# Sliding-window attention: the softmax sums divide the output tile instead of the probabilities

## The chip, the cores and the metric

The kernel runs on one core of a Trainium2 chip. The metric is device time in microseconds (us) of that core for one execution, lower being better. The engines named below are TensorE (PE in the profile, with its weight loads as PEld), VectorE (DVE), ScalarE (ACT), GpSimd (POOL) and SyncE (SP), which issues the transfers from HBM. PS is the PSUM memory with its eight banks of 128x512 float32, every other tile name is SBUF.

## The reference, cut

The program computes two transformer-like blocks one behind the other, for 512 tokens of width 1024. The change touches one part of it, the local (sliding-window) attention of the last layer of the second block: 16 query heads of width 64, four key/value heads, a window of 128 tokens, and a learned sink value per head that joins the softmax sum.

```python
def mixer_c(hn, pos, w_qkv, b_qkv, sinks, w_o, b_o):
    ...
    def block(args):                                   # 128 queries against 256 keys
        ...
        sc = jnp.einsum('btkgd,bskd->bkgts', qj, kj) * scale
        sc = jnp.where(valid, sc, -jnp.inf)
        m = jnp.maximum(jnp.max(sc, -1), sink)
        pr = jnp.exp(sc - m[..., None])
        den = jnp.sum(pr, -1) + jnp.exp(sink - m)
        pr = pr / den[..., None]
        return jnp.einsum('bkgts,bskd->btkgd', pr, vj)

    o = lax.map(block, (jnp.arange(nb), q))
    o = jnp.moveaxis(o, 0, 1).reshape(b, s, C_Q)
    return o.astype(hn.dtype) @ w_o + b_o
```

## The kernel before

**The whole program.** Activations lie with features on the partitions and tokens along the free axis. Each product with a weight is done as three matmuls, high part by high part and the two cross terms, so every float32 operand is split into a high half (HH, AH, WH) and a low half (HL, AL, WL). Weights arrive in panels of four 128x128 blocks: SyncE loads RAW, ScalarE copies it to WH, GpSimd subtracts to get WL.

**The order.** `PLAN` is one list of steps, written out by hand where it matters (`ORDER`, five pieces; the last one, `ORDER[4]`, holds the local attention). Each engine runs through the same list and issues its own part of each step. `LATE` shifts a step to a later or earlier place in the list for one engine alone, by the number given there. An engine executes its instructions strictly in that order and waits at semaphores (`e.wait_ge`), whose names are made by `up` where a result is finished and by `at` where it is wanted. PSUM banks are handed out in the order of the plan (`lend`, `bank`): a new tile takes the bank whose last user stands earliest in the plan, and TensorE waits until that user is through.

**The local attention.** The 16 heads are handled as eight pairs u = 0..7, and each pair in two halves n = 2u and 2u + 1 of 256 tokens. The steps are:

- `sl`, `sq`, `sr` (pair u): the query projection (24 wide matmuls), its scaling and bias, and its rotary embedding on VectorE, with a product on GpSimd.
- `ss` (half n): TensorE writes scores to two banks; VectorE scales and masks them into `s_p(n)`, a 128x1024 tile in AR or ACC, and takes row maxima; ScalarE takes four exponentials of 128x256 with running sums. The mark for their end is `s_exp`.
- `sx` (half n): VectorE adds the sink term to the four sums, takes four reciprocals per partition, and multiplies the whole 128x1024 tile by them. The mark for the end is `s_p`.
- `st` (half n, q = 0 or 1): TensorE transposes four 128x128 pieces of `s_p(n)` into a bank (helper `turned`, line 822), ScalarE copies that bank into `s_pt(u)`.
- `sp` (pair u): 28 small matmuls of the turned probabilities with the values into bank `swa_lo`; ScalarE copies the bank to the high half AH.
- `sc` (pair u): VectorE subtracts AH from the bank to get the low half AL.
- `o_open` (k = 0..7) and `to`: the output projection; row k of it (nine wide matmuls) needs AH and AL of pair k. These rows, and two tiles `pf` of another projection, are spread between the steps of the late pairs.

Helpers: `mm` is line 754 on TensorE, `tt` line 1377, `ts` line 1380 and `stt` line 1383 on VectorE, `act` line 2170 on ScalarE, `tt` on GpSimd line 2558. The reciprocal of `sx` is line 2143.

Of the kernel before, what the change touches and what calls it, by code (L numbers as in the profile page):

```python
# [11 lines left out]
ACT = mybir.ActivationFunctionType  # L12
# [400 lines left out]
def between(a, b):  # L413
# [102 lines left out]
        ("to", "nco", 7), ("fac", "nco"), ("x", "nco"), ("pf", 1, 1), ("grow", "nco", 0), ("grow", "nco", 1), ("bc", "nco"), ("pf", 1, 2),  # L516
        ("grow", "nco", 2), ("pf", 1, 3), ("hp", "nf1", 0), ("grow", "nco", 3), ("hp", "nf1", 1), ("u_open", 1, 0), ("grow", "nco", 4),
        ("u_open", 1, 1), ("hp", "nf1", 2), ("grow", "nco", 5), ("hp", "nf1", 3), ("u_open", 1, 2), ("hp", "nf1", 4), ("grow", "nco", 6),
        ("u_open", 1, 3), ("u_open", 1, 4), ("hp", "nf1", 5), ("u_open", 1, 5), ("grow", "nco", 7),
    ]  # L520
# [21 lines left out]
        ("d_sm", 1, 3): -2, ("d_sm", 2, 3): -2, ("d_sm", 3, 3): -2, ("d_sm", 5, 3): -2, ("d_sm", 6, 3): -2, ("d_sm", 7, 3): -2, ("g", 0, 0): 2,  # L542
# [5 lines left out]
    },  # L548
# [37 lines left out]
def program(nc, x_in, mem_in, p_in, pos1, pos2, lam_in, vec_in, cst_in, dm_in, wst, out, total, dry=False):  # L586
    blocks = []
    with ExitStack() as ctx:
# [22 lines left out]
        at = marks.at  # L611
# [122 lines left out]
        def tensor(e):  # L734
            def up(name, *i):
                return marks.up("pe", name, *i)
# [103 lines left out]
            for marks.step, (kind, *i) in enumerate(PLAN):  # L840
# [503 lines left out]
                elif kind == "st":  # L1344
                    n, q = i
                    e.wait_ge(*at("s_p", n))
                    turned(("s_turned", n, q), ("st", n, q), lambda t: s_p(n)[:, 2 * q + t // 2, 128 * (t % 2):128 * (t % 2) + 128])
                elif kind == "sp":
                    u = i[0]
                    o, pt = bank("swa_lo", u), s_pt(u)  # L1350
                    e.wait_ge(*at("s_turned", 2 * u + 1, 1))
                    if u == 0:
                        e.wait_ge(*at("sv", 3))
                    for q in range(4):
                        for kk in range(2):
                            for f in range(2):
                                g = 2 * (u // 4) + f
                                if q or kk:
                                    z = mm(o[64 * f:64 * f + 64, 128 * q:128 * q + 128], s_v[:, q - 1 + kk, 64 * g:64 * g + 64],
                                           pt[:, q, 128 * (2 * f + kk):128 * (2 * f + kk) + 128], kk == 0 or q == 0, kk == 1)  # L1360
                    z.then_inc(*up("mm", "sp", u))
            started.append(-(-len(blocks) // PT))

# [4 lines left out]
            "p i (f c) -> p (i f) c", f=2)  # L1368
        s_pt = lambda u: AR[:, 16:20, :] if u % 2 == 0 else ACC[:, 4:8, :]


        def vector(e):
# [85 lines left out]
            for marks.step, _, (kind, *i) in turns("vector"):  # L1458
# [678 lines left out]
                elif kind == "sx":  # L2137
# [4 lines left out]
                    e.wait_ge(*at("s_sum", n))  # L2142
                    e.reciprocal(st[:, 5, :], st[:, 5, :]).then_inc(*up("s_rec", n))
                    e.wait_ge(*at("s_rec", n))
                    tt(s_p(n), s_p(n), st[:, 5, :].unsqueeze(2).to_broadcast([128, 4, 256]), MUL).then_inc(*up("s_p", n))
                elif kind == "sc":
# [13 lines left out]
        def scalar(e):  # L2160
# [23 lines left out]
            for marks.step, s, (kind, *i) in turns("scalar"):  # L2184
# [362 lines left out]
                elif kind == "sp":  # L2547
                    u = i[0]
                    e.wait_ge(*at("mm", "sp", u))
                    act(AH[:, u, :], psum("swa_lo", u), ACT.Copy).then_inc(*up("swa_hi", u))  # L2550
# [240 lines left out]
```

## Time and profile before

| | us |
|---|---|
| the three runs timed | 3183.73, 3188.48, 3486.16 |
| their median | 3188.48 |
| the profiled execution's own time | 3188.79 |
| its span, first to last instruction | 3187.0 |

The profile's own execution is one of the usual ones: its time lies 0.3 us from the median, and its span 1.8 us below its time. Its page names the busy time of each engine, and the trace behind it gives each instruction's start, duration, and what ended the idle time before it. In the rows, `xN` is a count of instructions, a bracket `[0.95 <-DVE AR L1377]` is idle time of that engine before the row and the instruction whose end released it, and PEclk is the share of TensorE's full clock that was granted (1.0 is 2.4 GHz, half of it 1.2 GHz).

### The profile page before, as it was taken

The page shows a single profiled execution, that of the slowest core. Times are in us where ns is not written, and L with a number is a line of the kernel's source. Part 1 is how long each engine was busy: PE and PEld are TensorE (multiplying, and loading weights), DVE is VectorE, ACT ScalarE, POOL GpSimd, SP SyncE. Part 2 cuts the span into 40 slices and gives each one's busy share as a digit, 9 for nine tenths or more (in the row PEclk, how much of TensorE's full clock was granted, in tenths as well). Part 3 has the DMA queues.
Part 4 walks back from the last instruction along what each step waited for, and adds up shares of the span by engine and source line. Part 5 has one row for each costly group of instructions (what it writes and reads, how often), then busy time and mean ns, then how long its engine had stood idle before and what let it go on. Part 6 is the DMA issues. An engine that isn't in the chain of part 4 may idle for free. (4 is left out here: it accounts for less than half of the span.)

```text
span 3187.0 us, 41201 instructions
## 1 busy us (share of the span) xinstructions
PE 3118.8 (98%) x15470; PEld 2550.4 (80%) x15470; DVE 1128.8 (35%) x2287; ACT 1248.6 (39%) x2262; POOL 1718.5 (54%) x1339
## 2 busy tenths in 40 slices
PE   9999999999999999999999999999999988999999
PEld 8888877788777788788888878877888876788887
DVE  4312321123555533223222664523111349321114
ACT  4333333323544435343223533345333446643334
POOL 5555664555545465456555523246555653565554
PEclk9999999999999999999999999999999999999999
DMA  4333322232222233233333212123333321233332
GB/s 161 100 99 96 93 80 80 79 93 76 70 70 73 64 106 113 83 93 100 98 96 94 83 41 57 47 65 89 96 94 98 99 76 38 77 94 95 99 105 84
DMA packets 149844, 275.29 MB, mean 86 GB/s; under 512 B 16528, under 2 KB 17808, under 8 KB 149520
## 3 DMA queue, kind: packets, MB, share of 16 engines
q1 hardware_dynamic: 149648, 272.66, 29.7%
q8 instruction: 125, 2.05, 0.3%
q14 instruction: 71, 0.58, 0.1%
HBM read 270.50 MB, written 2.10 MB: 86 GB/s over the span
## 5 line engine op out<-in xcount | busy, mean ns | idle before, releaser
L2558 POOL TENSOR_TENSOR WL<-RAW,WH 128x512 fp32r<-128x512 f32 x1002 | 1299.2, 1309 | 885.1 <-ACT WH L2170 884.1
L2170 ACT ACTIVATE WH<-RAW 128x512 fp32r<-128x512 f32 x1002 | 619.3, 627 | 1010.8 <-PE PS L754 953.2
L754 PE MATMUL PS<-HH,WH 128*128 128x512 f32 x2264 | 895.1, 395 | 6.2 <-DVE HL L1383 2.8
L754 PE MATMUL PS<-HL,WH 128*128 128x512 f32 x2264 | 884.6, 391 | 1.4 <-DVE HL L1383 1.4
L754 PE MATMUL PS<-HH,WL 128*128 128x512 f32 x2264 | 884.6, 391 | 0.0
L754 PE MATMUL PS<-AH,WH 128*128 128x512 f32 (+1 forms) x1504 | 583.9, 388 | 5.7 <-ACT WH L2170 2.4
L754 PE MATMUL PS<-AL,WH 128*128 128x512 f32 (+1 forms) x1504 | 581.1, 386 | 2.6 <-POOL AL L2558 1.5
L754 PE MATMUL PS<-AH,WL 128*128 128x512 f32 (+1 forms) x1504 | 580.9, 386 | 1.0 <-POOL WL L2558 1.0
L754 PEld LDWEIGHTS PS<-HH,WH 128*128 128x128 f32 x2264 | 427.5, 189 | 97.8 <-issue 6.9
L754 PEld LDWEIGHTS PS<-HH,WL 128*128 128x128 f32 x2264 | 426.4, 188 | 90.5
L754 PEld LDWEIGHTS PS<-HL,WH 128*128 128x128 f32 x2264 | 427.1, 189 | 89.3 <-DVE HL L1383 3.6
L754 PEld LDWEIGHTS PS<-AH,WH 128*128 128x128 f32 x1504 | 284.2, 189 | 64.4 <-issue 3.9
L754 PEld LDWEIGHTS PS<-AL,WH 128*128 128x128 f32 x1504 | 284.2, 189 | 62.1 <-DVE AL L1377 3.6
L754 PEld LDWEIGHTS PS<-AH,WL 128*128 128x128 f32 x1504 | 284.0, 189 | 58.0 <-POOL WL L2558 1.9
L2558 POOL TENSOR_TENSOR AL<-TMP,AH 128x512 fp32r<-128x512 f32 x132 | 175.5, 1336 | 237.8 <-ACT AH L2170 237.8
L1377 DVE TENSOR_TENSOR TMP<-PS,RBT 128x512 f32<-128x512 f32 (+1 forms) x125 | 85.8, 690 | 470.4 <-PE PS L754 470.1
L754 PE MATMUL PS<-AR 64*64 64x64 f32 (+8 forms) x1652 | 223.2, 322 | 17.5 <-ACT AR L2170 4.9
L754 PEld LDWEIGHTS PS<-AR 64*64 64x64 f32 (+3 forms) x1652 | 154.0, 172 | 75.1 <-issue 42.6
L1377 DVE TENSOR_TENSOR ACC<-ACC,PS 128x512 f32<-128x512 f32 x136 | 93.5, 687 | 280.4 <-PE PS L754 280.4
L2558 POOL TENSOR_TENSOR TMP<-TMP 128x512 f32<-128x512 f32 (+1 forms) x92 | 117.8, 1281 | 109.6 <-ACT TMP L2170 107.8
L2558 POOL TENSOR_TENSOR SM<-SM,VC 128x4 f32<-128x4 f32 (+3 forms) x51 | 68.8, 1350 | 161.8 <-DVE PS L1380 156.2
L2170 ACT ACTIVATE TMP<-TMP 128x512 f32<-128x512 f32 x132 | 82.6, 626 | 179.3 <-DVE TMP L1383 134.1
(230 smaller groups left out, 2504.5 us busy)
## 6 DMA issues: line engine op xcount, KB each, us to landing
RAW<-in_wst SPq DMA_DIRECT2D x1002, 256.0 KB, 2.7
X<-in_x SPq DMA_DIRECT2D x8, 256.0 KB, 5.1
TMP<-in_p SPq DMA_DIRECT2D x8, 256.0 KB, 3.5
out<-X SPq DMA_DIRECT2D x8, 256.0 KB, 2.1
AR<-in_dm SPq DMA_DIRECT2D x1, 1024.0 KB, 7.1
AR<-in_mem SPq DMA_DIRECT2D x1, 1024.0 KB, 6.1
CST<-in_cst SPq DMA_DIRECT2D x1, 612.0 KB, 6.7
AR<-in_pos SPq DMA_DIRECT2D x2, 256.0 KB, 2.9
```

What stands on the lines that cost most here:

```text
L754: return e.matmul(o, l, r, start=a, stop=z, skip_group_check=True)
L1377: return e.tensor_tensor(o, a, b, op)
L2170: return e.activation(o, a, f, **kw)
L2558: return e.tensor_tensor(o, a, b, op)
```

## The change

The probabilities are left undivided. `st` no longer waits for `s_p` (the multiplication) but for `s_exp` (the exponentials). VectorE's product of 128x1024 in `sx` is gone; its reciprocal now reads the four sums with each repeated 64 times, and writes a 128x256 half of a new tile `s_rec(u)` in TMP. When `sp` has multiplied probabilities and values, TensorE transposes the four 128x128 quarters of `s_rec(u)` into a further bank `swa_rb`, which gives the reciprocals in the layout of the output tile; ScalarE copies it back over `s_rec(u)`; VectorE multiplies the bank `swa_lo` by it in place; only then ScalarE copies AH and VectorE subtracts AL. Per pair these are four transposes, one ScalarE copy and one VectorE product of 128x512 more, against two VectorE products of 128x1024 less.

```diff
                 elif kind == "st":
                     n, q = i
-                    e.wait_ge(*at("s_p", n))
+                    e.wait_ge(*at("s_exp", n))
...
                 elif kind == "sp":
                     u = i[0]
                     o, pt = bank("swa_lo", u), s_pt(u)
+                    e.wait_ge(*at("s_turned", 2 * u, 1))
                     e.wait_ge(*at("s_turned", 2 * u + 1, 1))
...
                     z.then_inc(*up("mm", "sp", u))
+                    e.wait_ge(*at("s_rec", 2 * u + 1))
+                    turned(("swa_rb", u), ("swa_rb", u), lambda t: quarter(s_rec(u), t))
...
+        s_rec = lambda u: tmp((0, 1, 4, 6)[u % 4])
...
                     tt(st[:, 5, :], st[:, 4, :], st[:, 3, :], ADD).then_inc(*up("s_sum", n))
                     e.wait_ge(*at("s_sum", n))
-                    e.reciprocal(st[:, 5, :], st[:, 5, :]).then_inc(*up("s_rec", n))
-                    e.wait_ge(*at("s_rec", n))
-                    tt(s_p(n), s_p(n), st[:, 5, :].unsqueeze(2).to_broadcast([128, 4, 256]), MUL).then_inc(*up("s_p", n))
+                    if n > 7:
+                        e.wait_ge(*at("swa_scaled", n // 2 - 4))
+                    e.reciprocal(half(s_rec(n // 2), n % 2), st[:, 5, :].unsqueeze(2).to_broadcast([128, 4, 64])).then_inc(*up("s_rec", n))
+                elif kind == "sp":
+                    u = i[0]
+                    e.wait_ge(*at("swa_rb", u))
+                    tt(psum("swa_lo", u), psum("swa_lo", u), s_rec(u), MUL).then_inc(*up("swa_scaled", u))
...
                 elif kind == "sp":
                     u = i[0]
-                    e.wait_ge(*at("mm", "sp", u))
+                    e.wait_ge(*at("mm", "swa_rb", u))
+                    act(s_rec(u), psum("swa_rb", u), ACT.Copy).then_inc(*up("swa_rb", u))
+                elif kind == "sc":
+                    u = i[0]
+                    e.wait_ge(*at("swa_scaled", u))
                     act(AH[:, u, :], psum("swa_lo", u), ACT.Copy).then_inc(*up("swa_hi", u))
```

In the tables, the steps `sc` move by a few places in `ORDER[4]`, and in `LATE` their shifts of 7 and 12 on VectorE give way to shifts of 2 for `sp` and `sc` of the first five pairs. One line of each:

```diff
-        ("sp", 0), ("st", 2, 0), ("sr", 3), ("ss", 5), ("sx", 4), ("st", 3, 0), ("sq", 4), ("sl", 4), ("st", 3, 1), ("st", 2, 1), ("sx", 5), ("sc", 0),
+        ("sp", 0), ("st", 2, 0), ("sr", 3), ("ss", 5), ("sc", 0), ("sx", 4), ("st", 3, 0), ("sq", 4), ("sl", 4), ("st", 3, 1), ("st", 2, 1), ("sx", 5),
...
-        ("g", 1, 0): 2, ("sc", 1): 12, ("sc", 2): 7, ("sc", 3): 7, ("sc", 4): 7, ("sc", 5): 7, ("sc", 6): 7, ("sc", 7): 7, ("hp", "nf1", 2): -4,
```

TensorE around `sp` of pair 0, before. The `64x128` rows are the value products, the `CST,ACC` rows the transposes of half 2:

```order
L754 MATMUL PS<-AR 64x128 [waits dve_sv,act_s]
L754 MATMUL PS<-AR 64x128 x13
L822 MATMUL PS<-CST,ACC 128x128 [waits dve_s]
L822 MATMUL PS<-CST,ACC 128x128 x3
L754 MATMUL PS<-AR 128x256 [waits dve_s]
```

The same place after:

```order
L753 MATMUL PS<-AR 64x128 [waits act_s,dve_sv]
L753 MATMUL PS<-AR 64x128 x13
L821 MATMUL PS<-CST,TMP 128x128 [waits dve_s]
L821 MATMUL PS<-CST,TMP 128x128 x3
L821 MATMUL PS<-CST,ACC 128x128 [waits dve_s,act_s]
```

The four transposes of `s_rec(0)` (`CST,TMP`) stand behind the value products and wait for VectorE's reciprocals; the transposes of the probabilities now wait for ScalarE's exponentials.

VectorE from `sr` of pair 3 to the masking of half 5, before:

```order
L1377 TENSOR_TENSOR SM<-SM 128x4 [waits act_s]
L2143 RECIPROCAL SM<-SM 128x4 [waits dve_s]
L1377 TENSOR_TENSOR ACC<-ACC,SM 128x1024 [waits dve_s]
L2104 STREAM_SHUFFLE PS<-AR 128x512 [waits act_s,dve_s]
L1377 TENSOR_TENSOR PS<-PS,TAB 128x512 [waits dve_s]
L1377 TENSOR_TENSOR AR<-TMP,PS 128x512 [waits dve_s,pool_s]
L1383 SCALAR_TENSOR_TENSOR AR<-PS,CST 128x256 [waits pe_mm]
```

The same place after:

```order
L1380 TENSOR_TENSOR SM<-SM 128x4 [waits act_s]
L2148 RECIPROCAL TMP<-SM 128x256 [waits dve_s]
L2107 STREAM_SHUFFLE PS<-AR 128x512 [waits act_s,dve_s]
L1380 TENSOR_TENSOR PS<-PS,TAB 128x512 [waits dve_s]
L1380 TENSOR_TENSOR AR<-TMP,PS 128x512 [waits dve_s,pool_s]
L1380 TENSOR_TENSOR PS<-PS,TMP 128x512 [waits act_swa]
L1386 SCALAR_TENSOR_TENSOR AR<-PS,CST 128x256 [waits pe_mm]
```

The product of 128x1024 has gone, the reciprocal is 64 times as wide, and the scaling of pair 0's output (`PS<-PS,TMP`) stands ahead of the masking of half 5.

VectorE behind the masking of half 15, the last of the attention, before:

```order
L1377 TENSOR_TENSOR SM<-SM 128x4 [waits act_s]
L2143 RECIPROCAL SM<-SM 128x4 [waits dve_s]
L1377 TENSOR_TENSOR ACC<-ACC,SM 128x1024 [waits dve_s]
L1377 TENSOR_TENSOR SM<-SM 128x4 [waits act_s]
L2143 RECIPROCAL SM<-SM 128x4 [waits dve_s]
L1377 TENSOR_TENSOR ACC<-ACC,SM 128x1024 [waits dve_s]
L1377 TENSOR_TENSOR AL<-PS,AH 128x512 [waits act_swa] x3
```

The same place after:

```order
L1380 TENSOR_TENSOR PS<-PS,TMP 128x512 [waits act_swa]
L1380 TENSOR_TENSOR SM<-SM 128x4 [waits act_s]
L2148 RECIPROCAL TMP<-SM 128x256 [waits dve_swa,dve_s]
L1380 TENSOR_TENSOR AL<-PS,AH 128x512 [waits act_swa]
L1380 TENSOR_TENSOR PS<-PS,TMP 128x512 [waits act_swa]
L1380 TENSOR_TENSOR SM<-SM 128x4 [waits act_s]
L2148 RECIPROCAL TMP<-SM 128x256 [waits dve_swa,dve_s]
L1380 TENSOR_TENSOR AL<-PS,AH 128x512 [waits act_swa]
L1380 TENSOR_TENSOR PS<-PS,TMP 128x512 [waits act_swa]
L1380 TENSOR_TENSOR AL<-PS,AH 128x512 [waits act_swa]
```

The scalings of pairs 5, 6 and 7 now stand between the last two halves' reciprocals and the subtractions.

## Rows read from the trace of the kernel before

**Rows 1.** The page: span, and busy time of each engine

```profile
span 3187.0 us, 41201 instructions
PE 3118.8 (98%) x15470; PEld 2550.4 (80%) x15470; DVE 1128.8 (35%) x2287; ACT 1248.6 (39%) x2262; POOL 1718.5 (54%) x1339
```

**Rows 2.** Windows: stretch, length, busy PE, PEld, DVE, ACT, POOL, clock, DMA share, GB/s

```profile
2616.10:2723.30 107.20, 90.58 (x610) 70.15 (x609) 99.50 (x225) 66.87 (x205) 39.15 (x33) 0.97 0.15 45
2723.30:2740.00 16.70, 16.70 (x120) 13.64 (x120) 1.41 (x3) 7.32 (x14) 5.15 (x5) 1.00 0.21 56
```

**Rows 3.** Waits of TensorE, then of VectorE, from 2616.1 to 2723.3

```profile
PE PS L822 <- DVE ACC L1377: 5.1, 4, 1.8
PE PS L822 <- DVE AR L1377: 4.7, 3, 2.3
...
DVE AR L1377 <- PE PS L754: 2.6, 1, 2.6
DVE ACC L1383 <- PE PS L754: 1.0, 1, 1.0
```

**Rows 4.** Timeline of VectorE (start, duration): one `sx` and what follows

```profile
2670.34 0.18 DVE L2143 RECIPROCAL SM<-SM 128x4 f32<-128x4 f32 x1
2670.56 1.23 DVE L1377 TENSOR_TENSOR ACC<-ACC,SM 128x1024 f32<-128x1024 f32 x1
2671.70 0.68 DVE L1377 TENSOR_TENSOR AR<-PS,RBT 128x512 f32<-128x512 f32 x1
```

**Rows 5.** Timeline of VectorE and GpSimd: the two slow products of 128x1024

```profile
2659.61 2.04 DVE L1377 TENSOR_TENSOR AR<-AR,SM 128x1024 f32<-128x1024 f32 x1
...
2719.11 2.07 DVE L1377 TENSOR_TENSOR ACC<-ACC,SM 128x1024 f32<-128x1024 f32 x1
...
2658.02 2.55 POOL L2558 TENSOR_TENSOR WL<-RAW,WH 128x512 fp32r<-128x512 f32 x2 [11.37 <-ACT WH L2170]
```

**Rows 6.** Groups by form, whole program: reciprocals (busy, mean ns of one)

```profile
L2143 DVE RECIPROCAL SM<-SM 128x4 f32<-128x4 f32 x16 | 2.9, 178 | 0.5
L1759 DVE RECIPROCAL SM<-SM 128x1 f32<-128x1 f32 x16 | 2.6, 162 | 7.6 <-ACT AR L2170 7.3
L1800 DVE RECIPROCAL Z<-Z 128x32 f32<-128x32 f32 x1 | 0.3, 295 | 0.0
L1799 DVE RECIPROCAL SC<-SC 128x16 f32<-128x16 f32 x1 | 0.3, 253 | 0.0
```

**Rows 7.** Groups by form, 2616.1 to 2723.3: nearest to what is added; exponentials

```profile
L1377 DVE TENSOR_TENSOR PS<-PS,TAB 128x512 f32<-128x512 f32 x8 | 5.6, 700 | 0.3
L2170 ACT ACTIVATE AR<-PS 128x512 f32<-128x512 f32 x17 | 9.5, 585 | 1.9 <-PE PS L822 1.9
L2170 ACT ACTIVATE ACC<-ACC,SM 128x256 f32<-128x256 f32 x32 | 15.9, 498 | 13.5 <-DVE SM L1377 13.5
```

**Rows 8.** Timeline of TensorE: eight transposes; the waits late in the attention

```profile
2683.70 1.09 PE L822 MATMUL PS<-CST,AR 128*128 128x128 f32 x8
2684.72 1.89 PE L754 MATMUL PS<-AR 64*128 64x128 f32 x16
...
2712.75 1.14 PE L754 MATMUL PS<-AR 64*128 64x256 f32 x8 [0.87 <-DVE SM L1377]
...
2721.24 0.65 PE L822 MATMUL PS<-CST,ACC 128*128 128x128 f32 x4 [0.97 <-DVE ACC L1377]
```

**Rows 9.** Timeline of TensorE, then ScalarE and VectorE, behind the last `sp`

```profile
2732.89 0.50 PE L754 MATMUL PS<-AH,WH 128*128 128x512 f32 x1
2733.23 0.39 PE L754 MATMUL PS<-AL,WH 128*128 128x512 f32 x1
2733.46 0.40 PE L754 MATMUL PS<-AH,WL 128*128 128x512 f32 x1
...
2733.01 0.60 ACT L2170 ACTIVATE AH<-PS 128x512 fp32r<-128x512 f32 x1 [2.72 <-PE PS L754]
...
2733.64 0.69 DVE L1377 TENSOR_TENSOR AL<-PS,AH 128x512 fp32r<-128x512 f32 x1 [4.10 <-ACT AH L2170]
```

More of the change, by code:

```diff
@@ L505 @@
         ("st", 0, 1), ("sx", 1), ("ss", 3), ("st", 1, 0), ("ss", 2), ("sr", 2), ("st", 1, 1), ("sx", 2), ("sl", 3), ("sq", 3), ("ss", 4), ("sx", 3),
[2 rows of a table removed]
[2 rows of a table added]
         ("sx", 7), ("ss", 8), ("st", 5, 1), ("ss", 9), ("sr", 5), ("st", 6, 1), ("sx", 8), ("sl", 6), ("sp", 2), ("st", 7, 0), ("st", 7, 1),
[7 rows of a table removed]
[L516 to L519, printed above, removed]
[6 rows of a table added]
+        ("to", "nco", 1), ("to", "nco", 2), ("to", "nco", 3), ("to", "nco", 4), ("to", "nco", 5), ("to", "nco", 6), ("to", "nco", 7), ("fac", "nco"),
+        ("x", "nco"), ("pf", 1, 1), ("grow", "nco", 0), ("grow", "nco", 1), ("bc", "nco"), ("pf", 1, 2), ("grow", "nco", 2), ("pf", 1, 3),
+        ("hp", "nf1", 0), ("grow", "nco", 3), ("hp", "nf1", 1), ("u_open", 1, 0), ("grow", "nco", 4), ("u_open", 1, 1), ("hp", "nf1", 2),
+        ("grow", "nco", 5), ("hp", "nf1", 3), ("u_open", 1, 2), ("hp", "nf1", 4), ("grow", "nco", 6), ("u_open", 1, 3), ("u_open", 1, 4),
+        ("hp", "nf1", 5), ("u_open", 1, 5), ("grow", "nco", 7),
     ]
```

31 rows, old and new, of tables (LATE, ORDER) are left out of this document.

## The prediction

> **What bounds the kernel now.** Read the page first. TensorE is busy 98% of the span [rows 1], so over the whole program only what TensorE executes and what makes it wait counts. The change sits in some 110 us near the end, and there the picture is another one: in the window from the first rotated query to the last product of probabilities, 107.2 us long, TensorE is busy 90.6 us and VectorE 99.5 [rows 2]. In the 16.7 us behind it TensorE has no gap at all, 16.70 busy [rows 2]. So the stretch is set by two engines in turn, and VectorE is the fuller one. The view of waits says who stops whom: TensorE idles 5.1 + 4.7 = 9.8 us for the seven products of `sx` that came late, and VectorE in its turn stands 2.6 + 1.0 = 3.6 us for TensorE [rows 3]. The reader should see two things: what the change frees (9.8 us of waits for a product that `st` no longer needs) is the upper end of the gain, and behind that wait stands a VectorE with hardly a free microsecond, whose other work, masking the scores and rotating the queries, TensorE needs just as much.
>
> **What VectorE loses and gets.** For one `sx` the timeline [rows 4] gives starts at 2670.34 (reciprocal), 2670.56 (product) and 2671.70 (next instruction): 0.22 + 1.14 = 1.36 us, of which nothing remains but a wider reciprocal. Its price is the open cost of this change. The trace has reciprocals of 1, 4, 16 and 32 elements at 162, 178, 253 and 295 ns [rows 6]. From 1 to 32 this is 133 ns over 31 elements, 4.3 ns each; from 4 to 32, 117 ns over 28, 4.2 ns each; 1 to 4 gives 5.3. A plain product of 1024 elements in 1.23 us is near 1.0 to 1.2 ns each [rows 4], so the reciprocal is some four times slower per element, and widening it by 64 is not free. At 4.2 ns the 256 elements take 178 + 252 x 4.2 = 1236 ns, say 1.23 us, as long as the product that goes. The ends: the step from 16 to 32 elements alone gives 42 / 16 = 2.6 ns (0.84 us), the step from 4 to 16 gives 75 / 12 = 6.3 ns (1.76 us). I take 4.2, the slope over the widest stretch and the one that the 1-element and the 4-element rows agree with. Since a following instruction starts 0.09 us before the reported end (1.14 against 1.23), the step is 1.14 and an `sx` saves 1.36 - 1.14 = 0.22 us.
>
> The row of 32 elements also speaks on a rule. The Trainium skill (VectorE: DVE Perf Modes, section "First, the fixed hardware budget") says that the reciprocal is an iterative divide with a repeat count of 8, and gives VectorE 0.96 GHz; if that meant 8 cycles for each element it would be 8.3 ns, an estimate from that page, and 2.28 us for the wide form. The row disagrees: 32 elements would need 267 ns of its 295, leaving 28 ns for what costs a 1-element reciprocal 162. By the rule the forecast below would become 3200.
>
> Added are eight products of the output bank, 128x512, PSUM by SBUF: the same form takes 700 ns [rows 7], a step of 0.61. Two of the sixteen large products ran 2.04 and 2.07 us instead of 1.23, the first of them while GpSimd was at a panel [rows 5]; these two excesses of 0.8 go with them. Over the whole attention VectorE's work thus changes by -16 x 0.22 - 1.6 + 8 x 0.61 = -0.2 us: **nothing**. The change swaps VectorE's work, it doesn't shrink it.
>
> **What TensorE loses and gets.** Four more transposes for each pair: eight of them advance TensorE by 1.02 us (2683.70 to 2684.72 [rows 8]), so 0.51 a pair, 4.1 in all, on TensorE's own path wherever it isn't waiting. Their new wait, for the pair's second reciprocal, stands behind `sp`; by the order the reciprocal has been issued five to ten steps earlier, with `st`, scores or a projection of TensorE between, so I cost it at nothing; were that cover gone, all that TensorE has queued (transposes, scores, projections) would stand behind it for up to one `sx`, 1.36 us. The 9.8 us of waits for products go: `st` needs exponentials, which ScalarE finishes some 2 us behind the masking (four of 498 ns [rows 7]). But then the next late thing is at hand: the scores of the next pair need the rotated query, and a bank for the scores needs the masking of earlier halves, both from the same VectorE queue. TensorE can run ahead only as far as VectorE does.
>
> So the sum follows VectorE up to the last place where TensorE waits for its masking, half 14, at 2712.75 [rows 8]; TensorE already waits 0.87 us there. Up to there VectorE gains: thirteen `sx` by 0.22, 2.9; one slow product, 0.8; its own waits for TensorE, of which the 1.0 goes and of the 2.6 I leave 0.7, since 24 wide matmuls still stand ahead of what it waits for, so 2.9; it loses five scalings (pairs 0 to 4), 3.05. That is 3.5 us earlier. Behind it only TensorE counts: a last wait for a product, 0.97 [rows 8], goes; three pairs' transposes come, 1.5.
>
> **The tail.** Before, the copy and the subtraction behind the last `sp` (0.60 and 0.69, the latter ending 2734.33) lay under row 6 of the output projection, which begins at 2732.89 and advances 0.23 a matmul (2733.23 to 2733.46 [rows 9]), 2.1 us for nine. Now four links stand there: ScalarE's copy 0.585 and the scaling 0.70 [rows 7], then 0.60 and 0.69, with some 0.15 between them 2.7 us, against 2.1 + 0.23 until the first matmul that wants AL. The excess is 0.4, and a panel's copy on ScalarE between the links can add another 0.6; I take 0.6.
>
> **The sum.** 3188.8 - 3.5 - 1.0 + 1.5 + 0.6 = **3186.4 us**, against the profiled execution's own time, which is the runs' median within 0.3 us. ScalarE's eight added copies, 4.7 us, lie on an engine that is busy 67 of 107 us [rows 2] and cost nothing there unless the last rival holds.
>
> **Rivals.**
>
> *The reciprocal is cheap.* At 2.6 ns it takes 0.84 us, thirteen times 0.39 less: another 5 us, 3181. For it speaks the last pair of rows; against it the 1- and 4-element rows. Even cheaper gains little more, since TensorE's own 4.1 us of transposes then bound it: 9.8 - 4.1 - 0.6 = 5.1 us, with a few waits of other kinds on top, so 3181 is the floor of this case too.
>
> *The reciprocal is dear, and the kernel gets slower.* VectorE stays the fuller engine, so each 0.1 us on the reciprocal costs 1.3 us by half 14. At 1.41 us (4.9 ns an element) the gain of 2.4 is eaten; at 6.3 ns it is 1.76 us, 13 x 0.53 = 6.9 more, 3193; a wide form at 8.3 ns each would give 3200. The jump from 4 to 16 elements speaks for it, the small increase to 32 against.
>
> *The chain through ScalarE holds up what stands behind it.* A pair's output now passes ScalarE, VectorE, ScalarE, VectorE, and both are in-order queues. If ScalarE reaches its copy late, behind a group of four exponentials (2 us), VectorE stands in front of the scaling with the masking of later halves queued behind it, and TensorE behind that. For pairs 0 to 4 the scaling was put two places later and TensorE's `sp` lies several microseconds ahead of it, which speaks against. At two to three such stops of 2 us, 5 us net, the time is 3191.
>
> That the wait on the product goes but nothing comes of it is the forecast itself, almost: 2.4 of 9.8 us remain.
>
> **How the numbers follow.** Forecast 0.58, its own range 3182 to 3190 (the unknowns of the sum, and 2.4 us either way for two undisturbed runs of the kernel before, 4.8 apart). Cheap reciprocal 0.17, dear 0.12, chain 0.13. The prediction is 3186. The range reaches from the cheap case less the run-to-run spread, 3178, to between the two prices of the dear case, 3197, and leaves out about 2 in 10. A measurement of this kernel can tell about 2%, 64 us, from no change; all cases lie within 14 us, so within 2% has 0.97, faster 0.02, slower 0.01, for something that none of the cases holds.
>
> **What would show it.** A wide reciprocal of 1.1 to 1.35 us; VectorE still over 90% busy in the attention; TensorE's waits for transposes of probabilities gone, and waits for the rotated query or for the masking in their place, 5 us or more in all; the attention shorter by 2 to 3 us; a gap below 1 us ahead of the last row of the output projection. The prediction is wrong if the reciprocal lies outside 0.84 to 1.76 us, or if VectorE waits for ScalarE ahead of the scalings by more than 3 us in total.

## The result, and the profile after

The changed kernel takes **3191.47 us** (median of 20 runs), the kernel before, run beside it, 3185.95 (20 runs). The ratio is 1.0018, 95% interval [1.0011, 1.0025]: slower by 5.7 us, 3.5 to 8.0. One run of the kernel before took 3486.16 us; the ratio goes by the others. By the bound of 2% that is no change; the forecast of 3186, 2.4 us below the profiled execution of the kernel before, had the sign wrong.

The groups of VectorE's instructions by form, from 2616 to 2740, answer to [rows 4] and [rows 6] (busy us, mean ns of one, then idle time ahead). The wide reciprocal takes 1753 ns, not 1236; the third row, the small sums, had a mean of 399 ns before (the last row, from the kernel before).

```profile
L2148 DVE RECIPROCAL TMP<-SM 128x256 f32<-128x256 f32 x16 | 28.0, 1753 | 0.6
L1380 DVE TENSOR_TENSOR PS<-PS,TMP 128x512 f32<-128x512 f32 x8 | 5.5, 693 | 10.4 <-ACT TMP L2177 10.4
L1380 DVE TENSOR_TENSOR SM<-SM 128x4 f32<-128x4 f32 x16 | 3.1, 195 | 0.1
...
L1377 DVE TENSOR_TENSOR SM<-SM 128x4 f32<-128x4 f32 x16 | 6.4, 399 | 0.2
```

The windows that answer to [rows 2] (length, then busy PE, PEld, DVE, ACT, POOL, the granted clock, DMA) show VectorE as full as before, 98.7 of 107.3 us, and TensorE with more to do, 93.4 against 90.6, at a clock of 0.95 instead of 0.97.

```profile
2616.00:2723.30 107.30, 93.40 (x625) 73.70 (x624) 98.68 (x209) 67.54 (x206) 34.00 (x33) 0.95 0.15 44
2723.30:2740.00 16.70, 16.48 (x124) 13.12 (x123) 7.15 (x10) 7.87 (x16) 3.86 (x3) 1.00 0.19 50
```

The waits, from 2600 to 2740, answer to [rows 3]. TensorE's 9.8 us for late products are gone. In their place stand many small ones and one of 3.6 us that the view puts down to nothing ("issue"). It lies at 2706.72, ahead of the first row of the output projection, which claims three PSUM banks at once. VectorE's last instruction on the rotated query of pair 7 ends at 2705.82 + 0.69 = 2706.51, 0.21 us ahead of it. I call this place the tie: a row of TensorE tied to one instruction of VectorE. That the row waits for this instruction is inferred from three things: in the kernel before the same row starts 0.21 us behind the same instruction (2704.02 + 0.69 = 2704.71 and 2704.92, the last two rows), though the view names ScalarE there; the run with the reciprocal twice keeps the 0.2 us; and in late_bank, below, the view names VectorE.

```profile
PE PS L753 <- DVE AR L1380: 3.8, 2, 2.2
PE PS L753 <- issue: 3.6, 1, 3.6
PE PS L753 <- DVE AL L1380: 1.7, 2, 1.5
PE PS L753 <- DVE SM L1380: 1.4, 1, 1.4
DVE PS L1380 <- ACT TMP L2177: 10.4, 4, 5.3
...
2705.82 0.69 DVE L1380 TENSOR_TENSOR AR<-TMP,PS 128x512 f32<-128x512 f32 x1
2706.72 0.77 PE L753 MATMUL PS<-AH,WH 128*128 128x512 f32 x1 [3.60 <-issue]
...
2704.02 0.69 DVE L1377 TENSOR_TENSOR AR<-TMP,PS 128x512 f32<-128x512 f32 x1
2704.92 0.47 PE L754 MATMUL PS<-AH,WH 128*128 128x512 f32 x1 [1.64 <-ACT ACC L2170]
```

VectorE's 10.4 us for ScalarE look like a chain that holds up the queue, but VectorE's timeline shows where they lie: 0.24 us at one scaling within the attention, the other 10.1 behind the last masking, where TensorE waits for VectorE only once, 0.22 us ahead of the last row of the output projection (the last row here, of TensorE).

```profile
2684.20 0.70 DVE L1380 TENSOR_TENSOR PS<-PS,TMP 128x512 f32<-128x512 f32 x1 [0.24 <-ACT TMP L2177]
...
2722.94 0.70 DVE L1380 TENSOR_TENSOR PS<-PS,TMP 128x512 f32<-128x512 f32 x1 [2.72 <-ACT TMP L2177]
...
2731.32 0.70 DVE L1380 TENSOR_TENSOR PS<-PS,TMP 128x512 f32<-128x512 f32 x1 [5.29 <-ACT TMP L2177]
...
2736.54 0.70 DVE L1380 TENSOR_TENSOR PS<-PS,TMP 128x512 f32<-128x512 f32 x1 [2.12 <-ACT TMP L2177]
...
2738.65 0.50 PE L753 MATMUL PS<-AL,WH 128*128 128x512 f32 x1 [0.22 <-DVE AL L1380]
```

To compare traces I use one stretch, from TensorE's first scores of the attention to VectorE's first instruction on the variance behind the output projection. The two rows of the kernel after: 2770.48 - 2618.33 = 152.15 us. In the kernel before the same two rows (the second pair) start at 2618.46 and 2767.00, 148.54 us. The stretch is 3.6 us longer.

```profile
2618.33 0.93 PE L753 MATMUL PS<-AR 64*128 64x128 f32 x8 [2.17 <-DVE AR L1380]
...
2770.48 0.16 DVE L1383 TENSOR_SCALAR SM<-PS 128x4 f32<-128x4 f32 x1 [31.89 <-PE PS L753]
...
2618.46 0.93 PE L754 MATMUL PS<-AR 64*128 64x128 f32 x8 [2.17 <-DVE AR L1377]
...
2767.00 0.16 DVE L1380 TENSOR_SCALAR SM<-PS 128x4 f32<-128x4 f32 x1 [32.67 <-PE PS L754]
```

### The profile page after: what moved, and what is told of

Its sections match the earlier page's. It is cut to its first block and busy times, and to the rows that moved or that the text cites. A ratio compares the mean times of both kernels' runs of the same rounds, so it can differ in the third digit from the quotient of the medians.

```text
span 3188.9 us, 41282 instructions
## 1 busy us (share of the span) xinstructions
PE 3123.4 (98%) x15502; PEld 2555.6 (80%) x15502; DVE 1134.1 (36%) x2279; ACT 1252.8 (39%) x2270; POOL 1713.8 (54%) x1339
```

## Experiments

Theory 1: the wide reciprocal is dear, and VectorE, the fuller engine, delivers late. Its rivals: theory 2, the chain of a pair's output through ScalarE holds up the in-order queues; theory 3, TensorE's added transposes are the cost; theory 4, the moved steps are. Each ratio is against runs of the kernel before that were taken beside it, whose medians lie between 3183.75 and 3186.45 us; it isn't the quotient of two medians of this table, and rows are best compared by their ratios. "Stretch" is that of one profiled execution, "low" the missing share of its granted clock in us, summed over seven windows of 20 us from 2613. It is an upper end of what the low clock cost, since TensorE also stands idle in these windows.

| kernel | median us | ratio to before, 95% | stretch | low |
|---|---|---|---|---|
| before | 3185.95 | 1 | 148.5 | 3.6 |
| after | 3191.47 | 1.0018 [1.0011, 1.0025] | 152.2 | 5.2 |
| narrow_copy | 3181.56 | 0.9983 [0.9975, 0.9991] | 143.4 | 3.6 |
| narrow_copy_again | 3181.07 | 0.9988 [0.9979, 0.9997] | 141.5 | 0 |
| wide_twice | 3215.25 | 1.0094 [1.0080, 1.0108] | 176.2 | 14.0 |
| before_new_order | 3185.56 | 1.0002 [0.9992, 1.0012] | 146.9 | 3.6 |
| undivided | 3175.41 | 0.9969 [0.9958, 0.9980] | 135.9 | 1.8 |
| half_wide | 3189.12 | 1.0015 [1.0006, 1.0023] | 150.3 | 5.4 |
| forecast_price | 3187.61 | 0.9999 [0.9990, 1.0009] | 148.1 | 3.6 |
| turn_twice | 3181.73 | 0.9995 [0.9986, 1.0004] | 143.8 | 1.8 |
| act_spread | 3189.22 | 1.0018 [1.0009, 1.0027] | 150.8 | 6.8 |
| late_bank | 3193.93 | 1.0030 [1.0018, 1.0042] | 155.5 | 8.8 |
| narrow_late_bank | 3182.95 | 0.9997 [0.9989, 1.0006] | 142.4 | 1.8 |

**The reciprocal narrow again** (narrow_copy, and once more as narrow_copy_again):

```diff
-e.reciprocal(half(s_rec(n // 2), n % 2), st[:, 5, :].unsqueeze(2).to_broadcast([128, 4, 64])).then_inc(*up("s_rec", n))
+e.reciprocal(st[:, 5, :], st[:, 5, :]).then_inc(*up("s_once", n))
+e.wait_ge(*at("s_once", n))
+e.tensor_copy(half(s_rec(n // 2), n % 2), st[:, 5, :].unsqueeze(2).to_broadcast([128, 4, 64])).then_inc(*up("s_rec", n))
```

> The changed kernel with the reciprocal taken of the four sums only (as before) and its result spread to 128x256 by a VectorE copy; all waits, turns, copies and scalings stay. Theory 1 (the wide reciprocal is dear, 1.67 us a step, and VectorE is what TensorE waits for): an `sx` falls from about 1.9 us to 0.2 + 0.2 + some 0.4 for the copy, 1.1 us less for each of 16, and the time falls below the kernel before, to 3181-3184 us. Theory 2 (the chain ScalarE, VectorE, ScalarE, VectorE of a pair's output holds up the queues) and theory 4 (the new order and delays of the steps cost it): no more than 1 us from the changed kernel, 3190-3192. Theory 3 (TensorE's four added transposes a pair): the same, 3190-3192.

> The kernel with the narrow reciprocal and the copy by VectorE once more, beside the two others on one chip: by its first result 0.9983 of the kernel before, 3181 us.

Measured: 3181.56 and 3181.07, below the kernel before both times, with the chain, the transposes and the order untouched. That is what theory 1 expected, and none of the rivals. VectorE's groups (2600 to 2745) show what replaced 28.0 us:

```profile
L2150 DVE COPY TMP<-SM 128x256 f32<-128x256 f32 x16 | 5.6, 349 | 0.6
...
L2148 DVE RECIPROCAL SM<-SM 128x4 f32<-128x4 f32 x16 | 2.8, 178 | 0.6
```

**The reciprocal twice** (wide_twice):

```diff
+e.reciprocal(half(s_rec(n // 2), n % 2), st[:, 5, :].unsqueeze(2).to_broadcast([128, 4, 64])).then_inc(*up("s_once", n))
+e.wait_ge(*at("s_once", n))
 e.reciprocal(half(s_rec(n // 2), n % 2), st[:, 5, :].unsqueeze(2).to_broadcast([128, 4, 64])).then_inc(*up("s_rec", n))
```

> The changed kernel with each wide reciprocal run twice (same input, same place). Theory 1: VectorE has no slack up to the last place where TensorE waits for it, so each of some 13 `sx` adds its 1.67-1.75 us: plus 20-24 us, 3211-3216 us. Theories 2 to 4 (chain, transposes, order): VectorE isn't what counts, plus 0-5 us, below 3197.

Measured: 3215.25, 23.8 us more than after, which is 14 times the 1.70 us of one more step. TensorE's timeline shows the same tie again: the first row of the output projection starts at 2724.80, the rotated query of pair 7 ends at 2723.89 + 0.69 = 2724.58; the 0.2 us between them are those of the kernel after. Up to this row, counted from the first scores (2616.53), the time grew by 19.9 us, which is 1.66 for each of the twelve `sx` ahead of it: there VectorE has no slack. The other 4.2 us of the stretch lie behind it, where the granted clock is lower (0.74 in the window of 20 us from 2713) and small waits for VectorE come back.

```profile
2724.80 0.77 PE L753 MATMUL PS<-AH,WH 128*128 128x512 f32 x1 [5.74 <-issue]
```

**The order alone** (before_new_order): the kernel before with the tables ORDER and LATE of the changed kernel, and one wait that the new order needs.

```diff
                     u = i[0]
                     o, pt = bank("swa_lo", u), s_pt(u)
+                    e.wait_ge(*at("s_turned", 2 * u, 1))
                     e.wait_ge(*at("s_turned", 2 * u + 1, 1))
```

> The kernel before, with its probabilities divided early as before, but with the order of steps and the delays of the changed kernel's two tables (and the one wait of a product on the first half's turned probabilities, which is done by then). Theory 4 (the order costs it): 3190-3192 us, as the changed kernel. Theories 1 to 3: the order alone changes nothing, 3184-3188.

Measured: 1.0002 [0.9992, 1.0012], at most 4 us of loss. Theory 4 falls as the cause of the 5.7; the order together with the late division is in narrow_copy, which is faster than before.

**Without the division** (undivided): the turn, the copy, the scaling and the wide reciprocal are out.

```diff
-e.wait_ge(*at("s_rec", 2 * u + 1))
-turned(("swa_rb", u), ("swa_rb", u), lambda t: quarter(s_rec(u), t))
...
-tt(psum("swa_lo", u), psum("swa_lo", u), s_rec(u), MUL).then_inc(*up("swa_scaled", u))
...
-act(s_rec(u), psum("swa_rb", u), ACT.Copy).then_inc(*up("swa_rb", u))
```

> The changed kernel without the division: the output of a pair is left undivided (no wide reciprocal, no turn, no copy of the turned sums, no scaling; the narrow reciprocal is taken and not used). It gives what the whole division of the changed kernel costs in time. Theory 1: below the kernel with the narrow reciprocal and a copy by the eight turns on TensorE, 0.5 us each where TensorE is the bound (2-4 us), so 3177-3181. Theory 2 (chain): this is the only one of the four that falls clearly below the kernel before, while the one with the copy stays at 3190-3192. Theory 3 (turns alone): it falls by at most 8 x 0.51 = 4 us from the changed kernel, 3187.

Measured: 3175.41, a little below what theory 1 expected. From the kernel with the copy this is 6 us by the medians (4.5 by the ratios), from the changed one 16: the wide reciprocal, in place of a narrow one with a copy, is the greater part of what the division costs.

**Half the width, then a copy** (half_wide), meant to set the price that was forecast:

```diff
+w, o = 32, half(s_rec(n // 2), n % 2)
+e.reciprocal(o[:, :, 0:w], st[:, 5, :].unsqueeze(2).to_broadcast([128, 4, w])).then_inc(*up("s_once", n))
+e.wait_ge(*at("s_once", n))
+e.tensor_copy(o[:, :, w:64], o[:, :, 0:1].to_broadcast([128, 4, 64 - w])).then_inc(*up("s_rec", n))
```

> The changed kernel with the price that was forecast for the wide reciprocal: the reciprocal of 128x128 elements (half of each block of 64) and a VectorE copy for the other half, by the measured 6.2 ns an element and the 0.21 us step of a 128x256 copy about 1.13 us a step instead of 1.67. If the price of the reciprocal is the only term of the forecast that was off: 3186.4 us. By the slope between the changed kernel and the one with its reciprocal twice (23.8 us for 1.70 us of step, 14 us for each us) 3191.5 - 14 x 0.54 = 3184, with the narrow form's 3181.6 as the floor. Chain, transposes or order as the cause: no change, 3190-3192.

Measured: 3189.12, above what either slope gave. The price wasn't reached. The timeline of VectorE, and behind it one row of GpSimd, shows why: the same copy takes 0.23 us alone and 1.10 while GpSimd is at a product. Its mean is 433 ns over 16, so the step was some 0.99 + 0.35 = 1.34 us, not 1.13. The run doesn't settle the question it was made for.

```profile
2625.45 0.23 DVE L2151 COPY TMP<-TMP 128x128 f32<-128x128 f32 x1
...
2626.38 0.95 DVE L2149 RECIPROCAL TMP<-SM 128x128 f32<-128x128 f32 x1
2627.37 1.10 DVE L2151 COPY TMP<-TMP 128x128 f32<-128x128 f32 x1
...
2627.11 1.27 POOL L2572 TENSOR_TENSOR TMP<-AR,TAB 128x512 f32<-128x512 f32 x1 [1.05 <-ACT AR L2180]
```

The Trainium skill (SBUF — State Buffer, section "SBUF: two separate sides") has GpSimd and VectorE share one pair of ports as an exclusive lock, for a VectorE instruction with two SBUF inputs or in a mode that takes both ports. These rows agree for the copy, which ends with GpSimd's product. The wide reciprocal of the kernel after, with one input, takes 1752 to 1754 ns in all 16 cases, so it shows no such collision; whether it runs in a mode that takes both ports, no run here shows.

**The price that was forecast, without a copy** (forecast_price):

```diff
-e.reciprocal(half(s_rec(n // 2), n % 2), st[:, 5, :].unsqueeze(2).to_broadcast([128, 4, 64])).then_inc(*up("s_rec", n))
+e.reciprocal(half(s_rec(n // 2), n % 2)[:, :, 0:44], st[:, 5, :].unsqueeze(2).to_broadcast([128, 4, 44])).then_inc(*up("s_rec", n))
```

> The changed kernel with the reciprocal on 44 of each 64 elements, 128x176 instead of 128x256, and nothing else in its place: the division of the other 20 columns is left out. By the measured 93 ns + 6.25 ns an element it takes 1.19 us, the price that was forecast (1.23), and there is no copy that could collide with GpSimd as in the run with half the width. If the price was the only wrong term of the forecast: 3186.4 us, within 2 either way, and the first row of the output projection begins some 6 us earlier behind the first scores than in the changed kernel (12 `sx` by 0.5). If the forecast had a second wrong term (GpSimd's collisions, the granted clock behind the gap, VectorE's waits): 3189 or more.

Measured: the reciprocal takes 1253 ns (forecast 1236). The ratio 0.9999 [0.9990, 1.0009] is 3182.7 to 3188.8 us against the median before, so it holds the forecast and "no change" alike, and the kernel after lies outside it. The first row of the output projection begins 2705.14 - 2620.87 = 84.27 us behind the first scores: 4.1 us earlier than in the kernel after, not 6, and 2.2 earlier than before. But of the 2.2 us all but 0.4 come back behind the row. The gap ahead of it is still 3.27 us, and the window from 2706 (second row, clock third from the end) shows the clock at 0.50. So the stretch is 148.1 us, 4.0 below after and only 0.4 below before, where the forecast had 2.4 below. The price is the greater part of the error: by the two ratios 0.0019 or 6 us of the 8 between forecast and result, give or take 4 by their intervals, and 3.9 by the medians. The rest, some 2 to 4 us, is other terms.

```profile
2705.14 0.65 PE L753 MATMUL PS<-AH,WH 128*128 128x512 f32 x1 [3.27 <-ACT ACC L2177]
...
2706.00:2708.00 2.00, 2.00 (x6) 1.60 (x5) 1.90 (x6) 0.16 (x1) 0.00 (x0) 0.50 0.00 0
```

**Rates by themselves** (rates): in the kernel before, while VectorE is idle at its start.

```diff
+e.memset(ar(18), 1.0).then_inc(*up("rates"))
+e.wait_ge(*at("rates"))
+a = 0
+for w in (4, 8, 16, 32, 64, 128, 256):
+    e.reciprocal(ar(17)[:, a:a + w], ar(18)[:, 0:w])
+    a += w
+four = ar(18)[:, 0:4].unsqueeze(2).to_broadcast([128, 4, 64])
+e.reciprocal(half(ar(16), 0), four)
```

(and two copies of 256 and one product, which met GpSimd and aren't used.)

> The kernel before with extra VectorE instructions in an idle stretch at its start, results not used: reciprocals of 4, 8, 16, 32, 64, 128 and 256 contiguous elements, one of 256 read from 4 by broadcast, copies of 256 by broadcast and contiguous, one product of 512. Theory 1a, a constant rate behind a fixed cost: 6.2-6.3 ns an element at all widths from 16 on (32 elements near 350 ns, 64 near 550, 128 near 950, 256 near 1750), broadcast and contiguous alike, so that the row of 32 elements at 295 ns was the odd one. Theory 1b, the broadcast is what is dear: contiguous 256 near 1240 ns, broadcast 1750. The time of the kernel itself moves by the few us added at its start and says nothing.

Measured, in VectorE's groups by form (busy, mean ns); L1465 is the one read by broadcast:

```profile
L1465 DVE RECIPROCAL AR<-AR 128x256 f32<-128x256 f32 x1 | 1.7, 1694 | 0.0
L1462 DVE RECIPROCAL AR<-AR 128x256 f32<-128x256 f32 x1 | 1.7, 1693 | 0.0
...
L1462 DVE RECIPROCAL AR<-AR 128x128 f32<-128x128 f32 x1 | 0.9, 895 | 0.0
...
L1462 DVE RECIPROCAL AR<-AR 128x64 f32<-128x64 f32 x1 | 0.5, 494 | 0.0
...
L1462 DVE RECIPROCAL AR<-AR 128x32 f32<-128x32 f32 x1 | 0.3, 293 | 0.0
L1462 DVE RECIPROCAL AR<-AR 128x16 f32<-128x16 f32 x1 | 0.2, 199 | 0.0
L1462 DVE RECIPROCAL AR<-AR 128x4 f32<-128x4 f32 x1 | 0.2, 178 | 0.0
L1462 DVE RECIPROCAL AR<-AR 128x8 f32<-128x8 f32 x1 | 0.2, 171 | 0.0
```

From 32 elements on each doubling costs 6.25 ns an element (401 / 64, 798 / 128), by broadcast or not: 1a holds in its rate and fails for the row of 32. That row wasn't the odd one. The line through these rows, 93 ns and 6.25 an element, gives 193 ns for 16 elements, measured 199; at 4 and 8 elements the instruction lies on a floor of 171 to 178 ns. The odd one is the row of 16 in [rows 6]: that instruction takes 253 or 254 ns in the profiles of before, after and this run alike. Why, stays open.

**TensorE's turns twice** (turn_twice), on the kernel with the copy:

```diff
-turned(("swa_rb", u), ("swa_rb", u), lambda t: quarter(s_rec(u), t))
+o = bank("swa_rb", u)
+for _ in range(2):
+    for t in range(4):
+        z = e.transpose(quarter(o, t), quarter(s_rec(u), t), ident)
+z.then_inc(*up("mm", "swa_rb", u))
```

> The kernel with the narrow reciprocal and the copy, and with each pair's four turns of the reciprocals on TensorE done twice. If TensorE is the bound once VectorE is relieved, each pair adds its 0.51 us: plus 4.1, 3185.7 us. If VectorE or ScalarE still sets the stretch there, only the three pairs behind the last such place count: plus 1.5, 3183.

Measured: 0.9995 against 0.9983 and 0.9988 without, 2.2 to 3.8 us more, while the medians and the stretches (143.8 against 143.4 and 141.5) lie closer. Inconclusive: the intervals are as wide as the difference that was to be told.

**The spread by ScalarE** (act_spread):

```diff
+elif kind == "sx":
+    n = i[0]
+    st = small("f", ("s_st", n % 4), 24).rearrange("p (a c) -> p a c", a=6)
+    e.wait_ge(*at("s_once", n))
+    if n > 7:
+        e.wait_ge(*at("swa_scaled", n // 2 - 4))
+    act(half(s_rec(n // 2), n % 2), st[:, 5, :].unsqueeze(2).to_broadcast([128, 4, 64]), ACT.Copy).then_inc(*up("s_rec", n))
```

> The changed kernel with the reciprocal of the four sums only and its result spread to 128x256 by ScalarE, which here waits for VectorE's reciprocal once more for each half. If ScalarE has room and its in-order queue doesn't matter (theory 1): as good as the copy by VectorE or better, since no copy meets GpSimd, 3179-3182 us. If waits of ScalarE on VectorE hold up exponentials and turned copies (theory 2 on a new wait): 3184 or more, with TensorE's waits put down to ScalarE.

Measured: 1.0018, as slow as the changed kernel though VectorE has neither the wide reciprocal nor the copy. The waits of TensorE and ScalarE (2605 to 2745) show a new one of ScalarE on the reciprocals, 13.7 us, and TensorE waits 8.5 us for ScalarE in all, against 2.6 in the kernel after. That is the sign that was named for theory 2. So theory 2 names a real danger, for a wait that this change doesn't have.

```profile
PE PS L753 <- ACT ACC L2175: 3.8, 2, 3.0
...
ACT TMP L2175 <- DVE SM L2146: 13.7, 8, 5.0
```

**The third output bank claimed later** (late_bank; narrow_late_bank is the same on the kernel with the copy):

```diff
-opened[kind] = [bank("mix_out", n, m) for m in range(3)]
+def one_by_one():
+    for m in range(3):
+        opened[kind].append(bank("mix_out", "nco", m))
+        yield opened[kind][m]
```

> The changed kernel, but the first row of the output projection claims its three output banks one by one instead of all ahead of its first matmul: only the third bank is the one that the rotated query of pair 7 holds. If TensorE's 3.6 us ahead of this row are a wait for that rotated query (theory 1, the tie), six matmuls of 0.23 us go ahead of the wait: minus 1.4 us. If the lower granted clock behind the gap (0.55 and 0.59 in the 4 us from 2706, where the same row's matmuls advance 0.43 us instead of 0.23) comes from the length of the gap, it goes as well or in part: up to another 1.6, so 3188.5-3190 us, and the matmuls behind the wait show 0.23 again. If the gap has another cause: no change, 3191.5, and the row begins where it began.

> The same edit on the kernel with the narrow reciprocal and the copy, where TensorE waits 2.4 us at this place: 3 to 6 matmuls go ahead of it, minus 0.7 to 1.4 us, 3180 us, 0.9978-0.9985 of the kernel before. It is the best version that these runs point to; if VectorE no longer sets this place, no change, 3181.3.

Measured: 3193.93 and 3182.95, no gain; the first looks slower than after, though the intervals of the two ratios meet. The six matmuls did go ahead, and the row's gap broke into 0.83 and 0.94 us, its matmuls advancing 0.23 each; the last three waited for VectorE's rotated query, which settles whose wait the 3.6 us were. But VectorE is no earlier. Its masking is the next late thing, 1.11 + 1.54 us a little further on, and there the clock fell (two windows of late_bank, clock third from the end). Work that TensorE did sooner in this stretch bought nothing.

```profile
2706.22 0.50 PE L753 MATMUL PS<-AH,WH 128*128 128x512 f32 x1 [0.83 <-ACT ACC L2186]
...
2708.13 0.50 PE L753 MATMUL PS<-AH,WH 128*128 128x512 f32 x1 [0.94 <-DVE AR L1389]
...
2714.21 0.63 PE L821 MATMUL PS<-CST,AR 128*128 128x128 f32 x4 [1.11 <-DVE ACC L1395]
2716.38 2.67 PE L753 MATMUL PS<-AR 64*128 64x256 f32 x8 [1.54 <-DVE SM L1389]
...
2716.00:2718.00 2.00, 1.62 (x7) 1.44 (x8) 1.93 (x6) 1.64 (x7) 0.44 (x1) 0.57 0.85 279
2718.00:2720.00 2.00, 2.00 (x8) 1.16 (x4) 2.00 (x5) 1.53 (x5) 0.40 (x1) 0.50 0.64 236
```

## Why the prediction was wrong, step by step

- **What bounds the stretch: right.** VectorE is the fuller engine; one more reciprocal costs 14 times its step, 12 of them ahead of the tie.
- **The price of the reciprocal: the step that failed.** 4.2 ns an element was a slope from 4 to 32 elements, laid across the floor and the rate. It is 6.25 (in its place 953 ns for 128, 1253 for 176, 1753 for 256 elements: 153 ns and 6.25 each), the upper end of the range, 6.3. The step of an `sx` went from 1.36 to 1.67 us instead of 1.14. The choice "widest stretch" was the mistake: by the rates run the row of 32 lay on the line (293 ns there, 295 in [rows 6]) and the rows of 1 and 4 on the floor, and a slope from one to the other is neither. The last pair, 16 to 32, was further off still, 2.6, because of the odd row of 16. That the upper end met the rate is luck, since it rests on the same odd row: with 199 ns in its place, 4 to 16 elements would give 1.8 ns each and 16 to 32 elements 6.0. The rival of a dear reciprocal had the case, its price and 3193; it was given 0.12. The chain's 3191 is the measured time by chance: its stops of 2 us aren't there, VectorE waited 0.24 us for ScalarE within the attention.
- **The rule of the Trainium skill** (VectorE: DVE Perf Modes, section "First, the fixed hardware budget"), read as 8 cycles an element, gave 8.3 ns and 3200. No run shows that; with the page's 0.96 GHz the measured rate is 6 cycles, an estimate. It had the direction right where the trace's slope had not.
- **The swap of VectorE's work is nothing: wrong by that.** From the first scores to the rotated query of pair 7 VectorE takes 2706.51 - 2618.33 = 88.18 us; before, 2704.71 - 2618.46 = 86.25. By the rows of that stretch: 12 `sx` +3.7 (forecast -2.6), four scalings +2.4 as forecast, a subtraction that now lies ahead of it +0.6, one slow product -0.8 as forecast, its waits -1.0 (forecast -2.9), and small sums that no longer meet GpSimd -2.4 (mean 407 to 209 ns, not forecast). That is +2.5, of which 1.9 are seen; 0.6 stays unresolved.
- **The tie: wrong place.** The last place where TensorE waits long for VectorE was forecast at the masking of half 14 [rows 8]; it is the first row of the output projection, whose third bank the rotated query of pair 7 holds. The tie was there in the kernel before too, with 1.64 us of wait that the view put down to ScalarE. Both late waits of [rows 8] are gone.
- **The turns and the tail: as forecast or less.** Three turns behind the tie are 1.5 us; the gap ahead of the last row is 0.22 us at 2738.65, instead of 0.6 more.
- **Left out: the granted clock.** Behind the 3.6 us gap the first row runs at 0.55 and 0.59 of full speed, its matmuls advancing 0.43 us instead of 0.23; its nine take 3.50 us up to TensorE's next instruction (2706.72 to 2710.22) against 2.15 before (2704.92 to 2707.07), +1.4. The forecast had no term for it.

The stretch then sums to 1.9 (tie) + 1.4 (clock) - 0.9 - 1.0 (waits gone) + 1.5 (turns) + 0.2 (tail) = 3.1 of the 3.6 us seen. The runs show 5.7 [3.5, 8.0]. The two profiled executions themselves are only 1.9 us apart (3190.70 and 3188.79), the one before being slower than most of its kernel, so what the medians add outside the stretch isn't settled.

What was forecast of the profile: VectorE over 90% busy, right; product waits replaced by waits for the rotated query and the masking, right; the reciprocal at 1.1 to 1.35 us and a shorter attention, wrong. Of the two signs of being wrong, the price stayed just inside its bounds (1.753 of 1.76 us), and the other one, VectorE waiting over 3 us for ScalarE ahead of the scalings, came up with 10.4 us but misled: nearly all of it lies where VectorE no longer sets the time.

## What to carry to other kernels

A price by extrapolation wants two rows on the line, not on the floor, and more than one instance of each. Where the rows curve and the widest lies far below the width that is wanted, as here 32 below 256, measure the width itself: a few instructions in an idle stretch were enough. When an operand is widened only to be spread, do the slow operation on the narrow form and spread with a copy: here 10 us, the difference between a loss of 5.7 and a gain of 4 to 5. Between two in-order engines that feed each other, moving the waiting engine's work ahead of a wait gained nothing here while the other had no slack.

## What the hardware showed that was not expected

The first windows of 2 us behind the 3.6 us gap, in the kernel after (clock third from the end), show TensorE at the lower of its two levels, 1.2 instead of 2.4 GHz, for most of 4 us. In the kernel before, behind gaps of 1.69 and 1.64 us at the same place, all windows show 1.00, and in late_bank, behind 0.83 and 0.94, too. The length of the gap alone doesn't decide it: earlier in the kernel before, the windows behind a gap of 1.79 us show 0.56 (the last row) and 0.58, and those of late_bank at 0.57 and 0.50 stand behind 1.11 and 1.54. What does decide stays open.

```profile
2704.00:2706.00 2.00, 0.00 (x0) 0.00 (x0) 1.86 (x5) 1.56 (x5) 0.00 (x0) 1.00 0.00 0
2706.00:2708.00 2.00, 1.28 (x3) 1.11 (x4) 1.97 (x6) 0.00 (x0) 0.00 (x0) 0.55 0.01 4
2708.00:2710.00 2.00, 2.00 (x7) 1.53 (x7) 1.93 (x5) 0.40 (x1) 0.00 (x0) 0.59 0.00 0
2710.00:2712.00 2.00, 2.00 (x16) 1.37 (x15) 1.97 (x4) 2.00 (x10) 0.00 (x0) 1.00 0.00 0
...
2648.00:2650.00 2.00, 1.80 (x7) 1.61 (x8) 1.86 (x5) 1.72 (x6) 0.00 (x0) 0.56 0.03 8
```

Such stretches come and go between executions of one kernel: narrow_copy's profile lost up to 3.6 us to them, its repetition none, and their stretches are 143.4 and 141.5 us long. So single profiles of these kernels can differ by some 2 us that have nothing to do with the edit.

Over many runs, though, the clock follows the edit. The mean granted clock of the timed runs is 0.9866 with the reciprocal twice, 0.9900 in the kernel before and 0.9907 with the narrow one, all three timed beside each other (5, 25 and 12 runs); in the kernel after it is 0.9892 (20 runs). From before to the reciprocal twice these are 0.0034 of 3186 us, up to 11 of the 29 us between them. So a late VectorE costs twice: by the wait itself, and by the lower clock of TensorE that tends to come with it. How much of the 5.7 us is the clock no run tells apart.
